# Conv output in four contiguous phases, head transposes at a step's end, conv product one merge iteration later

## The chip, the cores and the metric

The program runs on the eight cores of one Trainium2 chip. Each core computes one half (2048 tokens) of one of four sequences; no core waits for another. The metric is the device time of the slowest core in microseconds, as the median of several runs. A profile shows one execution on one core: TensorE (PE, its weight loads as PEld), VectorE (DVE), ScalarE (ACT), GpSimd (POOL) and SyncE (SP), and the DMA queues that POOL and SP feed.

## What is computed

The reference, cut to the parts around the change (one trunk layer, D = 1024, 8 heads of 128/256, convolution over 31 tokens):

```python
q, k, v, g, glu, gates = _split_proj(u_lat @ w_in + b_in)
o = retention_bidir(rope(q), rope(k), v)              # chunks of 128 tokens
ret = silu(g) * head_norm(o)
y_a = ret @ w_ret_out
za, zb = split(glu)
z = depthwise_conv(za * sigmoid(zb), conv_dw) + conv_dw_b   # width 31
z = silu(layernorm(z, ln_g, ln_b))                    # over the 1024 channels
y_b = z @ w_conv_out + b_conv_out
ga, gb = split(sigmoid(gates))
mix = (ga * y_a + gb * y_b) @ w_mix_out + b_mix_out
h = layernorm(ALPHA * x + gt_m * mix)
out = layernorm(ALPHA * h + gt_f * moe(modulate(h)))  # top-2 of 32 experts
```

## The kernel before

The program is written by hand, one instruction list for each engine, with semaphores; no scheduler moves anything. Each engine runs its list strictly in the order of the code. Between stages stands a fence: every engine drains, and every engine waits for all five.

**Stage 2, the heads (`p2_*`).** 128 steps g = 0..127, sixteen chunks for each of eight heads, after 16 steps of run-in. In step g TensorE makes the scores of chunk g (L704), transposes the normalised output R16 of chunk g-2 (L712, two matmuls against the identity), makes the output of chunk g-1 (L728 to L730, semaphore `p_po`), a state update (L690), the v and g projection of the next head's chunk (L745, eight matmuls of 512 columns, and L746), and in even steps a q or k projection of 512 tokens (L757), in odd ones its rotation (L764). The output of a chunk passes through DVE (L934 and L939 mean and variance, L944 minus mean times silu(g)), POOL (L640, L642: 1/sqrt), ACT (L829, writes R16), PE (L712) and ACT again (L809, `retT`). Scores of step g wait for L944 of chunk g-2 (`v_ot`), since they take its PSUM bank. `retT` is one buffer; when a head is full, SP copies it to HBM, and ACT may not write the next head's first chunk before that copy has landed (`d_retT`). At the end of the stage SP waits for the last copy, then comes the fence.

**Stage 3a, the convolution (`p3a_*`).** After GLU and a transpose, `Z` holds, for each of 32 channel groups g, 32 channels times 4 token phases on the 128 partitions. Nine matmuls of 512 columns (L1067) give the group's output in PSUM: partitions 32q to 32q+31 are output phase q, that is tokens 4n+q. ACT moves phases 0 to 2 to `z2` with the bias (L1107, three instructions of 32x512), DVE moves phase 3 (L1150) and also builds the tap matrices of the group 12 further on (L1116, first 20 groups of this part). `p3a_out` writes tokens in their natural order, so the 512 elements of one instruction lie four elements (8 bytes) apart.

**Stage 3c, LayerNorm and merge (`p3b_*`, `p3c_*`).** 32 iterations, eight tiles j of 128 output channels by four blocks of 512 tokens (order `P3C`: tiles 0 to 3 over all blocks, then tiles 4 to 7). PE makes in each iteration the two gates (L1256, 16 matmuls), the retention product (L1262, 16) and the conv product (L1265, 8); all three need weights of tile j in `WJ[j % 4]`, and L1262 needs `RB`, the block of `retT` that SP loads back from HBM. ACT takes the sigmoids of the gates (L1284, L1285), DVE multiplies and adds (L1303, L1304, L1307, semaphore `v_c`). The gates of iteration `it` wait for the sigmoids of `it-1` and for L1304 of `it-2`, which frees the PSUM banks that `it` uses. LayerNorm of the conv output goes block by block: squares (L1175, one ACT instruction of 4096 elements), sums by matmul (L1167, L1169), mean and 1/std (ACT and DVE), then eight times subtract and multiply on DVE (L1215, L1217) and silu on ACT (L1194). Blocks 0 and 1 are done at the start, block 2 in iteration 3, block 3 in iteration 7 (`P3B_AT`); on ACT and on DVE this work stands ahead of the iteration's own sigmoids and products. Beside all this POOL issues the conversion of the experts' weights to bf16 (`conv_experts`), and SP loads RB of round r when `p_y`, the conv products' semaphore, reaches 4(r-1). POOL loads the weights of tiles 4 to 7 when `p_y` reaches 13 to 16.

Of the kernel before, what the change touches and what calls it, by code (L numbers as in the profile page):

```python
# [644 lines left out]
def p2_sp(K, S, sp):  # L645
# [15 lines left out]
    sp.wait_ge(S("d_retT"), 16 * H)  # L661


def p2_pe(K, S, pe):
# [30 lines left out]
    for g in range(-16, LAST + 2):  # L695
# [10 lines left out]
        if g >= 2:  # L706
            b = g - 2
            pe.wait_ge(S("a_r16"), b + 1)
            if b >= 1:
                pe.wait_ge(S("a_rT"), b)  # L710
            for vt in range(2):
                ins = pe.transpose(K.PSB[0][:, vt * 128:(vt + 1) * 128], K.R16[b % 2][:, vt * 128:(vt + 1) * 128], K.identb)  # L712
            ins.then_inc(S("p_rT"), 1)
# [66 lines left out]
def p2_act(K, S, act):  # L780
# [19 lines left out]
    for g in range(-16, LAST + 2):  # L800
        h, j = g // 16, g % 16
        units = step_units(g)
        if g >= 2:
            b = g - 2
            bh, c = b // 16, b_chunk(b)
            act.wait_ge(S("p_rT"), b + 1)
            if b % 16 == 0 and bh > 0:
                act.wait_ge(S("d_retT"), 16 * bh)
            act.activation(K.retT[:, :, c * 128:(c + 1) * 128], K.PSB[0][:, 0:256].rearrange("p (a b) -> p a b", a=2),  # L809
                           AF.Copy).then_inc(S("a_rT"), 1)  # L810
# [1040 lines left out]
def build_program():  # L1851
# [461 lines left out]
```

## Time and profile before

| | us |
|---|---|
| median of 3 runs (2917.79 to 3019.23) | 2921.9 |
| profiled execution | 2919.4 |
| its span on the slowest core (core 1) | 2918.3 |
| spans of the eight cores | 2866.9 to 2918.3 |
| stage 2 on core 1 | 336 to 1202 |
| stage 3a: projections; convolution | 1205 to 1369; 1369 to 1509 |
| stage 3c, the merge | 1509 to 1897 |
| stage 3d (mix, router) and 4 (experts) | 1897 to 2918 |

Over the span PE is busy 69%, DVE 46%, ACT 34%, POOL 20%. These shares mix stages with different limits, so the change has to be read stage by stage. The stages are separated by fences: what a stage gives or loses passes to the end of the program.

### The profile page before, as it was taken

The page shows a single profiled execution, that of the slowest core. Times are in us where ns is not written, and L with a number is a line of the kernel's source. Part 1 is how long each engine was busy: PE and PEld are TensorE (multiplying, and loading weights), DVE is VectorE, ACT ScalarE, POOL GpSimd, SP SyncE. Part 2 cuts the span into 40 slices and gives each one's busy share as a digit, 9 for nine tenths or more (in the row PEclk, how much of TensorE's full clock was granted, in tenths as well). Part 3 has the DMA queues.
Part 4 walks back from the last instruction along what each step waited for, and adds up shares of the span by engine and source line. Part 5 has one row for each costly group of instructions (what it writes and reads, how often), then busy time and mean ns, then how long its engine had stood idle before and what let it go on. Part 6 is the DMA issues. An engine that isn't in the chain of part 4 may idle for free.

```text
span 2918.3 us, 35425 instructions; the slowest of 8 cores (2866.9 to 2918.3 us)
## 1 busy us (share of the span) xinstructions
PE 2011.8 (69%) x9559; PEld 919.6 (32%) x9559; DVE 1329.5 (46%) x2446; ACT 981.5 (34%) x1870; POOL 578.1 (20%) x939
## 2 busy tenths in 40 slices
PE   4879387777878873598646898947733788777600
PEld 2434133333333331244212343424421344333200
DVE  4954255555555554234625321246673233222376
ACT  2951334433433342223985311113310122111122
POOL 0000123333333323210010020000001334333200
PEclk8989798999888886699868998967756899898855
DMA  8548977878789679849929699342206888988755
GB/s 167 158 93 139 160 86 88 109 100 105 90 107 118 77 96 116 102 52 109 118 53 132 108 126 127 65 125 101 98 33 209 254 267 236 273 272 230 275 209 187
DMA packets 252525, 406.33 MB, mean 139 GB/s; under 512 B 77359, under 2 KB 196811, under 8 KB 246060
## 3 DMA queue, kind: packets, MB, share of 16 engines
q0 software_dynamic: 208496, 297.61, 60.2%
q1 hardware_dynamic: 43838, 106.44, 12.5%
q8 instruction: 87, 1.43, 0.2%
q14 instruction: 104, 0.85, 0.1%
HBM read 587.48 MB, written 169.37 MB: 259 GB/s over the span
## 4 chain that ended last, share of the span: by engine, by line
PE 41%; DMA 18%; DVE 12%; issue 11%; ACT 11%; POOL 3%; POOLq 2%; DVEq 1%; ACTq 0%; SPq 0%
DMA sb_we<-we_s,sb_widx 10%; PE pp_ps L745 6%; PE pp_ps L1736 4%; PE pp_ps L1042 4%; PE pp_ps L757 3%; ACT sb_z L1107 3%; PE pp_ps L1352 3%; PE pp_ps L1256 3%; PE pp_ps L1262 2%; PE pp_ps L1367 2%; POOLq L91 2%; PE pp_ps L1748 2%; DMA sb_rb<-retT_s 2%; PE pp_ps L469 2%; ACT sb_tt L1402 2%
## 5 line engine op out<-in xcount | busy, mean ns | idle before, releaser
L1736 PE MATMUL pp_ps<-sb_we,sb_xt 128*128 128x512 bf16 x1008 | 270.6, 430 | 110.2 <-DMA sb_we<-we_s,sb_widx 109.9
L745 PE MATMUL pp_ps<-sb_wvg,sb_u_own 128*128 128x512 bf16 x1024 | 298.3, 444 | 41.2 <-DMA sb_wq<-w_in 41.1
L1817 DVE TENSOR_TENSOR sb_hb<-sb_sgm,pp_ps 128x512 bf16<-128x512 f32 x63 | 43.3, 687 | 339.7 <-PE pp_ps L1736 309.2
L1736 PEld LDWEIGHTS pp_ps<-sb_we,sb_xt 128*128 128x128 bf16 x1008 | 105.1, 108 | 252.2 <-issue 173.1
L745 PEld LDWEIGHTS pp_ps<-sb_wvg,sb_u_own 128*128 128x128 bf16 x1024 | 108.3, 110 | 178.8 <-issue 102.6
L1781 ACT ACTIVATE sb_sgm<-pp_ps 128x512 f32<-128x512 f32 x63 | 37.6, 597 | 299.8 <-PE pp_ps L1736 294.6
L1107 ACT ACTIVATE sb_z<-pp_ps,sb_cwp 32x512 bf16<-32x512 f32 x96 | 133.4, 1389 | 13.2 <-PE pp_ps L1067 10.8
L1042 PE MATMUL pp_ps<-sb_wvg,sb_u_own 128*128 128x512 bf16 x512 | 124.5, 387 | 11.4 <-DMA sb_bz<-b_in 11.4
L829 ACT ACTIVATE sb_r<-sb_ot,sb_rs 128x256 bf16<-128x256 f32 x128 | 64.9, 507 | 198.7 <-POOL sb_rs L642 198.6
L640 POOL TENSOR_SCALAR sb_rv<-sb_mv 128x1 f32<-128x1 f32 x128 | 28.4, 222 | 496.8 <-DVE sb_mv L939 496.8
L1303 DVE TENSOR_TENSOR sb_ga<-pp_ps,sb_ga 128x512 f32<-128x512 f32 x32 | 22.1, 691 | 226.7 <-PE pp_ps L1265 218.0
L1683 POOL DMA_INDIRECT sb_we<-we_s,sb_widx x63 | 63.1, 1001 | 297.7 <-PE pp_ps L1748 296.6
L1774 ACT ACTIVATE sb_xt<-pp_pse 128x1024 bf16<-128x1024 bf16 x63 | 64.5, 1024 | 166.8 <-PE pp_pse L1724 165.2
L1748 PE MATMUL pp_ps<-sb_we,sb_hT 128*128 128x512 bf16 x504 | 119.0, 379 | 1.2 <-DVE sb_hT L1823 1.2
L1067 PE MATMUL pp_ps<-sb_Z,sb_dg 128*128 128x512 bf16 x288 | 85.5, 458 | 41.1 <-ACT sb_z L1107 33.3
L1808 DVE TENSOR_TENSOR sb_y<-pp_ps,sb_gtf 128x512 f32<-128x512 f32 x126 | 87.0, 691 | 52.5 <-PE pp_ps L1748 50.3
L712 PE MATMUL pp_psb<-sb_cstb,sb_r 128*128 128x128 bf16 x256 | 37.7, 233 | 105.0 <-ACT sb_r L829 104.8
L1284 ACT ACTIVATE sb_ga<-pp_ps,sb_fm 128x512 f32<-128x512 f32 x32 | 22.0, 687 | 229.7 <-PE pp_ps L1256 229.6
L951 DVE CAST sb_vv<-pp_ps 128x256 bf16<-128x256 f32 x128 | 53.8, 420 | 96.2 <-PE pp_ps L746 95.2
L816 ACT ACTIVATE sb_L<-sb_Sl 128x256 bf16<-128x256 f32 x120 | 49.9, 416 | 133.6 <-DVE sb_Sl L903 133.6
L1367 PE MATMUL pp_ps<-sb_wr,sb_tt 128*128 128x36 f32 x256 | 57.0, 404 | 52.7 <-ACT sb_tt L1402 52.7
L924 DVE SCALAR_TENSOR_TENSOR sb_T_<-pp_ps,sb_fm,sb_coso 128x512 f32<-128x512 f32 x64 | 48.0, 751 | 91.0 <-ACT sb_qb L853 91.0
(353 smaller groups left out, 4277.2 us busy)
## 6 DMA issues: line engine op xcount, KB each, us to landing
we_s<-w_exp_gate POOLq DMA_DIRECT2D x32, 1024.0 KB, 24.1
we_s<-w_exp_up POOLq DMA_DIRECT2D x32, 1024.0 KB, 32.3
we_s<-w_exp_down POOLq DMA_DIRECT2D x32, 1024.0 KB, 39.4
sb_rb<-retT_s SPq DMA_DIRECT2D x8, 2048.0 KB, 33.2
sb_yg<-y_s SPq DMA_DIRECT2D x32, 512.0 KB, 6.5
sb_wvg<-w_in POOLq DMA_DIRECT2D x24, 512.0 KB, 19.2
sb_xt<-xa SPq DMA_DIRECT2D x18, 512.0 KB, 4.8
sb_xt<-xo SPq DMA_DIRECT2D x16, 512.0 KB, 4.1
```

The lines of the kernel that those rows point to most:

```text
L745: pe.matmul(pv[:], lhsT=K.u_own[:, k, c * 128:(c + 1) * 128], rhs=W["wvg"][:, k, :], start=(k == 0), stop=False)
L757: ins = pe.matmul(K.PSQ[:], lhsT=wt[:, k, :], rhs=K.u_own[:, k, blk * 512:(blk + 1) * 512], start=(k == 0), stop=(k == 7))
L829: act.activation(K.R16[b % 2][:], K.OT[b % 2][:], AF.Copy, scale=K.RS[b % 2][:, 0:1]).then_inc(S("a_r16"), 1)
L1042: pe.matmul(pz[:], lhsT=K.u_own[:, k, nb * 512:(nb + 1) * 512].rearrange("p (n f) -> p n f", f=4)[:, :, p], rhs=wz[:, k, :], start=(k == 0 ...
L1067: ins = pe.matmul(pc[:], lhsT=K.DG[:, g % DGR, x * 128:(x + 1) * 128], rhs=K.Z[:, g, x:x + ZN], start=(x == 0), stop=(x == 8))
L1107: act.activation(p3a_out(K, g, q), K.PS[g % 6][32 * q:32 * q + 32, :], AF.Identity, bias=K.cwp[32 * q:32 * q + 32, 36 * NG + g:36 * NG + g ...
L1256: ins = pe.matmul(K.PS[4 + q][:], lhsT=W["wg"][:, k, q * 128:(q + 1) * 128], rhs=K.u_own[:, k, bs], start=(k == 0), stop=(k == 7))
L1352: pe.matmul(K.PS[half][:], lhsT=K.comb[:, k, ts_], rhs=K.wmo[:, k, hs], start=(k == 0), stop=False)
L1367: ins = pe.matmul(K.PS[4 + tile % 2][:, 0:36], lhsT=K.T32[tile % 2][:, dt, :], rhs=K.wr32[:, dt, :], start=(dt == 0), stop=(dt == 7))
L1736: ins = pe.matmul(K.PS[j][:], lhsT=X[:, k * 128:(k + 1) * 128], rhs=W[:, j * 4096 + k * 512:j * 4096 + (k + 1) * 512], start=(k == 0), sto ...
L1748: ins = pe.matmul(K.PS[2 + half][:], lhsT=K.HT[i % 2][:, f * 128:(f + 1) * 128], rhs=W[:, c0:c0 + 512], start=(f == 0), stop=(f == 3))
L1808: v.tensor_tensor(K.Y[i % 3][:, half * 512:(half + 1) * 512], K.PS[2 + half][:], K.gtf[:, half * 512:(half + 1) * 512], ALU.mult).then_inc ...
```

## The change

There are three parts. First, `z2` keeps each block's tokens as four runs, one for each phase: an eviction writes 512 neighbouring elements, and the readers (`z2_blk`) take four runs of 128. The square of a block becomes eight ACT instructions of 512 elements. The conv product alone must give tokens in their natural order: its moving operand steps through the four phases, so neighbouring columns lie 512 elements (1024 bytes) apart. Second, in stage 2 the transpose of R16 and its eviction stand at the end of a step on PE and on ACT; the wait for the last copy of `retT` moves behind the fence. Third, in the merge the conv product of an iteration is issued at the end of the next one, and the sums of LayerNorm stand behind the gates of iterations 0, 3 and 7.

```diff
 def p3a_out(K, g, q):
-    return K.z2[32 * g4:32 * g4 + 32, ct, :].rearrange("p (n f) -> p n f", f=4)[:, :, q]
+    return K.z2[32 * g4:32 * g4 + 32, ct, q * ZN:(q + 1) * ZN]
+def z2_blk(K, ct, blk):
+    return K.z2[:, ct, :].rearrange("p (f n) -> p f n", f=4)[:, :, blk * 128:(blk + 1) * 128]
 def p3b_square(K, S, act, blk):
-    act.activation(K.comb[:, :, bs], K.z2[:, :, bs], AF.Square).then_inc(S("a_sq"), 1)
+    for ct in range(8):
+        ins = act.activation(four(K.comb[:, ct, bs]), z2_blk(K, ct, blk), AF.Square)
+    ins.then_inc(S("a_sq"), 1)
 def p3c_pe(K, S, pe):
+    def conv_out(it):
+        j, blk, r = P3C[it]
+        pe.wait_ge(S("a_lnz"), 8 * (blk + 1))
+        for k in range(8):
+            ins = pe.matmul(K.PS[it % 2 * 2 + 1][:], lhsT=K.WJ[j % 4]["wco"][:, k, :],
+                            rhs=z2_blk(K, k, blk).rearrange("p f n -> p n f"), start=(k == 0), stop=(k == 7))
+        ins.then_inc(S("p_y"), 1)
     for it, (j, blk, r) in enumerate(P3C):
-        for sblk in P3B_AT.get(it, ()):
-            p3b_pe(K, S, pe, sblk)
         if blk == 0:
+            if j >= 4 and j % 4 == 0:
+                conv_out(it - 1)
             pe.wait_ge(S("d_wj%d" % (j % 4)), 64 * (j // 4 + 1))
         if it >= 1:
             pe.wait_ge(S("a_g"), 2 * it)
         if it >= 2:
             pe.wait_ge(S("v_c"), 3 * (it - 2) + 2)
         ...
+        for sblk in P3B_AT.get(it, ()):
+            p3b_pe(K, S, pe, sblk)
         ...
-        pe.wait_ge(S("a_lnz"), 8 * (blk + 1))
-        for k in range(8):
-            ins = pe.matmul(K.PS[i2 * 2 + 1][:], lhsT=W["wco"][:, k, :], rhs=K.z2[:, k, bs], start=(k == 0), stop=(k == 7))
-        ins.then_inc(S("p_y"), 1)
+        if it >= 1 and not (it == 16):
+            conv_out(it - 1)
+    conv_out(31)
 def p2_sp(K, S, sp):
-    sp.wait_ge(S("d_retT"), 16 * H)
 def p3a_sp(K, S, sp):
     sp.dma_start(out=K.cwp[:], in_=K.cwp_d).then_inc(S("d_cwp"), 16)
+    sp.wait_ge(S("d_retT"), 16 * H)
```

On PE in stage 2, one odd and one even step in the middle of a head, before (L704 scores, L712 the transposes, L728 to L730 the chunk's output):

```order
L764 MATMUL pp_ps<-sb_qb,sb_cstb 128x512
L704 MATMUL pp_ps<-sb_qT,sb_kT 128x128
L712 MATMUL pp_psb<-sb_cstb,sb_r_0 128x128 x2
L728 MATMUL pp_ps<-sb_vv,sb_sm 128x256
L729 MATMUL pp_ps<-sb_L_0,sb_qf 128x256
L730 MATMUL pp_ps<-sb_S,sb_qbk 128x256
L690 MATMUL pp_ps<-sb_vv,sb_ktf 128x256
L745 MATMUL pp_ps<-sb_wvg,sb_u_own 128x512 x8
L746 MATMUL pp_ps<-sb_bvgb,sb_cstb 128x512
```

and of the changed kernel at the same place (L703 scores, L719 to L721 the chunk's output, L775 the transposes):

```order
L755 MATMUL pp_ps<-sb_qb,sb_cstb 128x512
L775 MATMUL pp_psb<-sb_cstb,sb_r_1 128x128 x2
L703 MATMUL pp_ps<-sb_qT,sb_kT 128x128
L719 MATMUL pp_ps<-sb_vv,sb_sm 128x256
L720 MATMUL pp_ps<-sb_L_0,sb_qf 128x256
L721 MATMUL pp_ps<-sb_S,sb_qbk 128x256
L689 MATMUL pp_ps<-sb_vv,sb_ktf 128x256
L736 MATMUL pp_ps<-sb_wvg,sb_u_own 128x512 x8
L737 MATMUL pp_ps<-sb_bvgb,sb_cstb 128x512
```

The transposes no longer stand between the scores and the output of a chunk; they come at the step's end, by then of the other R16 buffer.

On PE at the start of the merge, before (L1167 and L1169 sums of LayerNorm, L1256 gates, L1262 retention product, L1265 conv product):

```order
L1167 MATMUL pp_ps<-sb_z,sb_cstb 128x512 x8
L1169 MATMUL pp_ps<-sb_comb,sb_cstb 128x512 x8
L1256 MATMUL pp_ps<-sb_u_own,sb_wvg 128x512 x16
L1262 MATMUL pp_ps<-sb_rb,sb_wvg 128x512 x16
L1265 MATMUL pp_ps<-sb_z,sb_wq 128x512 x8
L1256 MATMUL pp_ps<-sb_u_own,sb_wvg 128x512 x16
L1262 MATMUL pp_ps<-sb_rb,sb_wvg 128x512 x16
L1265 MATMUL pp_ps<-sb_z,sb_wq 128x512 x8
```

and of the changed kernel (L1176 and L1178 sums, L1274 gates, L1282 retention product, L1256 now the conv product):

```order
L1274 MATMUL pp_ps<-sb_u_own,sb_wvg 128x512 x16
L1176 MATMUL pp_ps<-sb_z,sb_cstb 128x512 x8
L1178 MATMUL pp_ps<-sb_comb,sb_cstb 128x512 x8
L1282 MATMUL pp_ps<-sb_rb,sb_wvg 128x512 x16
L1274 MATMUL pp_ps<-sb_u_own,sb_wvg 128x512 x16
L1282 MATMUL pp_ps<-sb_rb,sb_wvg 128x512 x16
L1256 MATMUL pp_ps<-sb_z,sb_wq 128x512 x8
L1274 MATMUL pp_ps<-sb_u_own,sb_wgj 128x512 x16
L1282 MATMUL pp_ps<-sb_rb,sb_wro 128x512 x16
L1256 MATMUL pp_ps<-sb_z,sb_wq 128x512 x8
```

The gates of the first iteration stand ahead of the sums, and the first conv product stands behind the second iteration's retention product, directly ahead of the third iteration's gates.

## Rows read from the trace of the kernel before

**Rows 1.** Busy time by stretch: us, PE, PEld, DVE, ACT, POOL, PEclk, DMA share, GB/s
```profile
1369.00:1509.00 140.00, 85.46 (x288) 30.21 (x288) 70.71 (x53) 133.20 (x96) 6.70 (x8) 0.77 0.72 77
1509.00:1897.00 388.00, 311.37 (x1344) 135.37 (x1344) 111.65 (x167) 103.59 (x125) 32.52 (x37) 0.90 0.82 114
```

**Rows 2.** Groups by line, 1369 to 1509: busy us, mean ns | idle before <-releaser
```profile
L1107 ACT ACTIVATE sb_z<-pp_ps,sb_cwp 32x512 bf16<-32x512 f32 x96 | 133.4, 1389 | 13.2 <-PE pp_ps L1067 10.8
L1067 PE MATMUL pp_ps<-sb_Z,sb_dg 128*128 128x512 bf16 x288 | 85.5, 458 | 41.1 <-ACT sb_z L1107 33.3 <-DVE sb_Z L1147 7.8
L1150 DVE TENSOR_SCALAR sb_z<-pp_ps,sb_cwp 32x512 bf16<-32x512 f32 x32 | 43.5, 1360 | 49.2 <-PE pp_ps L1067 48.7
L1116 DVE TENSOR_TENSOR sb_dg<-sb_cwp,sb_cstb 128x1152 bf16<-128x1152 f32 x20 | 27.2, 1358 | 0.6
```

**Rows 3.** The same view, evictions of 512 neighbouring elements, 0 to 1198
```profile
L853 ACT ACTIVATE sb_qb<-pp_ps,sb_fm 128x512 bf16<-128x512 f32 x56 | 38.5, 687 | 9.8 <-PE pp_ps L757 9.8
...
L519 DVE CAST sb_GT<-pp_ps 128x512 bf16<-128x512 f32 x16 | 10.7, 685 | 47.9 <-PE pp_ps L469 47.9
```

**Rows 4.** One line's instructions: PEld with 8-byte and unit step, ns min/median/max
```profile
L1042 PEld LDWEIGHTS pp_ps<-sb_wvg,sb_u_own x512: 111/113/152, 1209.4 to 1358.6; 128*128 128x128 bf16 x171
...
L757 PEld LDWEIGHTS pp_ps<-sb_u_own,sb_wk x256: 95/98/151, 339.7 to 1059.3; 128*128 128x128 bf16 x128
```

**Rows 5.** Groups by line, DVE reduce read with 128-byte and unit step
```profile
L1577 DVE TENSOR_REDUCE sb_rt_off<-sb_rt_Lm 128x32 f32<-128x512 f32 x1 | 1.0, 1007 | 0.1
...
L1532 DVE TENSOR_REDUCE sb_rt_k<-sb_rt_oh 128x16 f32<-128x512 f32 x1 | 0.7, 686 | 0.1
```

**Rows 6.** PE's waits, heads 1-7 (414:1122), then last head: total us, times, longest
```profile
PE pp_psb L712 <- ACT sb_r L829: 79.4, 57, 3.9
...
PE pp_psb L712 <- ACT sb_r L829: 25.4, 15, 7.5
```

**Rows 7.** Timeline, last head: start, duration, engine, instruction [idle before <-releaser]
```profile
1140.17 0.37 PE L728 MATMUL pp_ps<-sb_vv,sb_sm 128*128 128x256 bf16 x1
...
1142.85 0.48 DVE L944 SCALAR_TENSOR_TENSOR sb_ot<-pp_ps,sb_mv,sb_sg 128x256 f32<-128x256 f32 x1 [0.17 <-DVE sb_mv L939]
...
1145.36 0.37 PE L728 MATMUL pp_ps<-sb_vv,sb_sm 128*128 128x256 bf16 x1
```

**Rows 8.** The chain that ended last, at stage 2's end: start, us, what
```profile
1198.60 3.87 DMA retT_s<-sb_retT
```

**Rows 9.** PE's waits in the merge, 1509 to 1900: total us, times, longest
```profile
PE pp_ps L1167 <- ACT sb_comb L1175: 32.0, 2, 25.1
PE pp_ps L1256 <- ACT sb_gb L1285: 25.4, 2, 12.7
PE pp_ps L1262 <- DMA sb_rb<-retT_s: 15.1, 2, 12.0
PE pp_ps L1256 <- DMA sb_wgj<-w_in: 13.3, 2, 7.0
PE pp_ps L1265 <- ACT sb_z L1194: 7.9, 1, 7.9
```

**Rows 10.** Timeline of the merge
```profile
1545.30 3.57 PE L1265 MATMUL pp_ps<-sb_z,sb_wq 128*128 128x512 bf16 x8 [7.95 <-ACT sb_z L1194]
...
1549.04 0.69 DVE L1303 TENSOR_TENSOR sb_ga<-pp_ps,sb_ga 128x512 f32<-128x512 f32 x1 [4.80 <-PE pp_ps L1265]
...
1549.65 0.74 DVE L1304 SCALAR_TENSOR_TENSOR sb_gb<-pp_ps,sb_fm,sb_gb 128x512 f32<-128x512 f32 x1
```

**Rows 11.** PE's timeline: end of a norm block, and two neighbouring iterations
```profile
1576.61 1.89 PE L1169 MATMUL pp_ps<-sb_comb,sb_cstb 128*128 128x512 bf16 x8
...
1599.82 5.60 PE L1256 MATMUL pp_ps<-sb_u_own,sb_wvg 128*128 128x512 bf16 x16 [12.69 <-ACT sb_gb L1285]
...
1672.99 3.62 PE L1256 MATMUL pp_ps<-sb_u_own,sb_wgj 128*128 128x512 bf16 x16
...
1681.63 3.62 PE L1256 MATMUL pp_ps<-sb_u_own,sb_wgj 128*128 128x512 bf16 x16
```

More of the change, by code:

```diff
@@ L705, in p2_pe @@
                       ).then_inc(S("p_sc"), 1)
[L706 to L713, printed above, removed]
         if 1 <= g <= LAST:
@@ L777, in p2_pe @@
             ins.then_inc(S("p_kt"), 1)
+        if g >= 2:
+            b = g - 2
+            pe.wait_ge(S("a_r16"), b + 1)
+            if b >= 1:
+                pe.wait_ge(S("a_rT"), b)
+            for vt in range(2):
+                ins = pe.transpose(K.PSB[0][:, vt * 128:(vt + 1) * 128], K.R16[b % 2][:, vt * 128:(vt + 1) * 128], K.identb)
+            ins.then_inc(S("p_rT"), 1)
 def p2_act(K, S, act):
@@ L802, in p2_act @@
         units = step_units(g)
[L803 to L810, printed above, removed]
         for u in units:
@@ L853, in p2_act @@
             act.activation(K.QB[ri % 2][:], K.PSQ[:], AF.Identity, bias=K.fm[:, bc:bc + 1]).then_inc(S("a_qb"), 1)
+        if g >= 2:
+            b = g - 2
+            bh, c = b // 16, b_chunk(b)
+            act.wait_ge(S("p_rT"), b + 1)
+            if b % 16 == 0 and bh > 0:
+                act.wait_ge(S("d_retT"), 16 * bh)
+            act.activation(K.retT[:, :, c * 128:(c + 1) * 128], K.PSB[0][:, 0:256].rearrange("p (a b) -> p a b", a=2),
+                           AF.Copy).then_inc(S("a_rT"), 1)
 def p2_dve(K, S, v):
@@ L1073, in p3a_out, with four @@
     g4, ct = g % 4, g // 4
-    return K.z2[32 * g4:32 * g4 + 32, ct, :].rearrange("p (n f) -> p n f", f=4)[:, :, q]
+    return K.z2[32 * g4:32 * g4 + 32, ct, q * ZN:(q + 1) * ZN]
+def z2_blk(K, ct, blk):
+    return K.z2[:, ct, :].rearrange("p (f n) -> p f n", f=4)[:, :, blk * 128:(blk + 1) * 128]
+def four(ap):
+    return ap.rearrange("p (f n) -> p f n", f=4)
 def p3a_act(K, S, act):
@@ L1166, in p3b_pe @@
     for ct in range(8):
-        pe.matmul(K.PS6[:], lhsT=K.onesb, rhs=K.z2[:, ct, bs], start=(ct == 0), stop=(ct == 7))
+        pe.matmul(K.PS6[:], lhsT=K.onesb, rhs=z2_blk(K, ct, blk), start=(ct == 0), stop=(ct == 7))
     for ct in range(8):
@@ L1190, in p3b_silu @@
 def p3b_silu(K, S, act, blk):
-    bs = slice(blk * 512, (blk + 1) * 512)
     for ct in range(8):
         act.wait_ge(S("v_ln"), 16 * blk + 2 * ct + 2)
-        act.activation(K.z2[:, ct, bs], K.lnt[ct % 2][:], AF.Silu, bias=K.fm[:, R_LB + ct:R_LB + ct + 1],
+        act.activation(z2_blk(K, ct, blk), four(K.lnt[ct % 2][:]), AF.Silu, bias=K.fm[:, R_LB + ct:R_LB + ct + 1],
                        scale=K.fm[:, R_LG + ct:R_LG + ct + 1]).then_inc(S("a_lnz"), 1)
@@ L1208, in p3b_norm_dve @@
     i2 = blk % 2
-    bs = slice(blk * 512, (blk + 1) * 512)
     v.wait_ge(S("a_var"), 2 * blk + 2)
@@ L1214, in p3b_norm_dve @@
             v.wait_ge(S("a_lnz"), blk * 8 + ct - 1)
-        v.tensor_tensor(tm[:], K.z2[:, ct, bs], K.mean[i2][:], ALU.subtract).then_inc(S("v_ln"), 1)
+        v.tensor_tensor(four(tm[:]), z2_blk(K, ct, blk), four(K.mean[i2][:]), ALU.subtract).then_inc(S("v_ln"), 1)
         v.wait_ge(S("v_ln"), 16 * blk + 2 * ct + 1)
@@ L2046, in build_program @@
         fence(4)
-        S.clear(("fence", "d_conv", "d_wz0", "d_wz1"))
+        S.clear(("fence", "d_conv", "d_wz0", "d_wz1", "d_retT"))
         fence(5)
```

## The prediction

> **What bounds the kernel now.** I read the table of stretches first. The convolution takes 140.0 us with ACT busy 133.2 of them and PE 85.5 at a mean granted clock of 0.77; the merge takes 388 us with PE busy 311 [rows 1]. Then the groups of the convolution: ACT's 96 evictions take 1389 ns each, 133.4 us, and PE's largest releaser there is that eviction, 33.3 us; DVE's 32 take 1360 ns, its tap builds 1358 ns, 20 of them [rows 2]. ACT is the bound: 3 x 1.39 = 4.2 us for each group, 32 groups. In stage 2 the waits of PE show one line that the change moves: the transposes wait for R16 79.4 us in the first seven heads (57 times) and 25.4 us in the last [rows 6]. In the merge PE waits 25.4 us for ACT's sigmoids, 15.1 for RB's loads, 13.3 for weights [rows 9]; else it runs without a gap, an iteration in 1681.63 - 1672.99 = 8.64 us, 40 matmuls of 0.216 us [rows 11]. All of this is PE, ACT or DVE in a fixed order, so each part is costed as a change of that order.
>
> **Evictions, contiguous.** Moving 512 neighbouring fp32 elements from PSUM to bf16 takes ACT 687 ns with a bias, and DVE 685 ns [rows 3]. So ACT needs 3 x 0.69 = 2.06 us for a group. DVE needs 0.69 + 1.36 = 2.05 with a tap build. PE needs 9 x 0.216 = 1.94 at the full clock. Three engines end up within 6% of each other and I take 2.07 us. 32 x 2.07 = 66, plus the first group's matmuls at half clock (9 x 0.43 = 3.9, nothing to evict before they end), plus 1.8 for the second, also slow: 72 us in place of 140. **-68 us.** Bounds: no gain, if the price is not that of the step between elements; -72, if ACT's instructions overlap a little.
>
> **The last copy of retT.** SP's wait of 3.87 us stands alone ahead of the fence [rows 8]; now it lies beside the next stage. **-4 us.**
>
> **Transposes at the step's end.** In the last head the loop is: chunk output, DVE to L944, scores, *wait for R16*, transposes, chunk output. From L728 at 1140.17 to L728 at 1145.36 it takes 5.2 us, and L944 ends at 1143.33 [rows 7]. Without the transposes in between, scores start 0.15 later at 1143.48 and the output 0.1 behind them, 1143.6: the loop is 3.4 us. The rest of the loop (DVE, and scores waiting on it) stays and sets the pace. That step is one of the longer ones: without the longest (7.5, at the head's border) the other 14 waits are 17.9 us, and 0.3 us for the transposes themselves leaves the loop 15 times, so this head gives 17.9 + 4.5 = 22 us. In the other heads, 79.4 us of waits fall away at their place, 1.4 us each; what is late next is L944 for the scores, and ACT's block of k evictions, whose start depends on R16's eviction and comes earlier with it. I count 80% of the waits: 63 us. **-85 us**, between -30 (the wait turns into a wait for L944 in the full heads) and -125 (all waits, and a faster clock behind fewer gaps). The eviction to `retT` moves on ACT past k's and q's evictions, 0.4 us; the wait for the copy at a head's border moves with it and keeps its length. SP and POOL issue what they did; POOL's 1/sqrt comes in the same order.
>
> **The merge, order.** The gates of iteration it need L1304 of it-2. Before, the product that L1304 reads was issued a whole iteration earlier, so there was no wait. Now it is the instruction directly ahead. The chain: PE's last matmul ends at 1545.30 + 3.57 = 1548.87, 0.17 behind its slot; L1303 starts at 1549.04, L1304 ends at 1550.39 [rows 10]; PE sees it 0.15 later. 0.17 + 0.17 + 1.35 + 0.15 = 1.84 us for each iteration from the third on. Queued behind it are the gates, hence the sigmoids; nobody hides it. Six of these 30 fall under longer waits (iterations 3, 4, 8, 18, 19, 24), 24 x 1.84 = +44. Next, the norm of blocks 2 and 3: from the end of the sums at 1578.50 to the gates at 1599.82 the chain of statistics, subtract and silu takes 21.3 us, of which 12.7 were a wait [rows 11]. Now DVE comes to it only behind the previous merge, which waits for the deferred product, and PE has nothing left to do: +9 each, +18. Gone are the wait for the squares in iteration 3 (32.0 - 25.1 = 6.9) and for the first silu (7.9) [rows 9]: -15. New is that DVE works off the norm of block 1 ahead of the merge of iteration 1, and ACT the silu ahead of the sigmoids: I find gates of iteration 3 6.7 us late. The weights of tiles 4 to 7 and RB are requested one iteration later, +8.6, but the weight waits (13.3) and RB waits (15.1) take up about 9 of all this. The squares as eight instructions cost some 1 us, in the start. 44 + 18 - 15 + 7 + 8.6 - 9 = **+53 us**.
>
> **The merge, the conv product's operand.** 256 matmuls now read columns 1024 bytes apart. No row shows a matmul with such a moving operand. From below: weight loads from `u_own` with an 8-byte step take 113 ns for 98 [rows 4], 15 ns for 128 columns, 0.28 us for a matmul of 512 in place of 0.216. From above: DVE reading with a step of 128 bytes takes 1007 ns for 686 [rows 5]; less some 150 ns of fixed time that is 1.67 ns an element, and at this pace a matmul takes 0.855 us. I take twice the duration now, 0.43 us, the geometric middle between 1 and 4 times: 32 x 8 x 0.216 = +55, of which the DMA waits take up 14. **+41 us.** The Trainium skill ("Advanced Engine Details and Errata", Memory Cachelines) says that SBUF has 16-byte lines, that a stream needs two hits on a line for full speed, and that elements on different lines cost; by it this edit loses. By the DVE row the loss is +129 for the product, by the weight load's next to nothing.
>
> **Sum.** Against the profiled execution's 2919.4: -68 - 4 - 85 + 53 + 41 = -63, 2856. The median of the runs is 2.5 above that execution; I say 2857.
>
> **Rivals.**
> *The product reads at full pace* (0.22 to 0.28 us). For it: PE took the 8-byte step of weights with 15%. Then 2919 - 68 - 4 - 85 + 53 = 2815.
> *The product reads at DVE's pace*, 0.855 us: 32 x 5.1 = 163, less 34 under DMA waits, +129: 2944, slower than before. It decides from the point where the sum is zero: 63 + 41 = 104 us for the product, 3.5 us an iteration beyond 14 to 34 absorbed, that is from some 0.7 us a matmul. Against it: another engine, and the weight load's mere 15 ns. By the 16-byte lines of the Trainium skill's "Advanced Engine Details and Errata" (Memory Cachelines) a stepped weight load touches 64 lines, an estimated 107 ns at 1.67 each, near the 113 that the trace shows, which would speak for it.
> *The evictions stay at 1.39 us*, because 32 partitions at different offsets are the price and not the step. ACT and DVE pay nearly the same, 1389 and 1360 ns [rows 2], which points to memory and speaks against it; rows with 32 partitions and unit step are missing. Then 2857 + 68 = 2925, no change. The Trainium skill ("SBUF — State Buffer", "Door 1: The DMA port swizzle") says bf16 may be stepped by up to eight elements for free; by that rule the step of four cost nothing and this rival holds.
> *Stage 2 gives only 30*: L944 or ACT's order is late at once. 2857 + 55 = 2912.
>
> **How the numbers follow.** Chances: the forecast's case 0.35, its own range 2830 to 2900 (product 0.3 to 0.6 us, stage 2 between -60 and -110); full pace 0.29; DVE's pace 0.20; evictions unchanged 0.05; stage 2 giving little 0.11. Below: full pace with stage 2 at its bound, 2815 - 40 = 2775. Above: 2944 and a little of stage 2 lost, 2960. I give 2775 to 2960. A measurement here tells about 2% from no change, 58 us: faster is below 2863. Faster: 0.28 of full pace, 0.22 of the forecast's case, 0.04 of the rest, 0.54. Slower by 2% (above 2980): DVE's pace with stage 2 giving little, or with gates at half clock behind a slow product, 0.11. Same: 0.35.
>
> **What would show it.** Convolution stretch near 72 us, evictions 0.69 us on both engines, PE there above a clock of 0.9. Stage 2 near 780 us, the line of transposes without waits, L944 the main releaser of scores. In the merge: each iteration's gates idle 1.8 us behind L1304's successor; gates of iterations 4 and 8 idle above 20 us; no wait for squares; the pitch of the conv product's matmuls, 0.22, 0.43 or 0.85, decides between forecast and the first two rivals. The merge stretch would be 441, 482 or 570 us. If it stays below 430, the wait for DVE isn't there and the order part is wrong. If ACT's evictions stay above 1.3 us, the first step is wrong.

## The result and the profile after

The changed kernel takes 3034.7 us (median of 4 runs, 3019.5 to 3179.8) against 2924.3 for the kernel before in the same rounds: 1.035 times as long, 95% interval 1.031 to 1.039. In some executions of any of these kernels the cores of one die show a lower granted clock and the time is some per cent longer (the 3179.8 us is one), so every ratio and, from here on, every median is of the other executions: 3029.6 us changed, 2921.9 before, 108 more. The profiled execution is 3038.7 us (core 1), 120.4 longer than that of before. The prediction said 2857 us.

The busy times by stretch answer to [rows 1]: us, then PE, PEld, DVE, ACT, POOL, and the granted clock, the DMA share and GB/s. The first stretch shown is stage 2 from its second head on, then the convolution, then the merge.

```profile
336.00:1116.00 780.00, 600.69 (x2996) 266.08 (x2994) 448.16 (x1103) 309.25 (x769) 279.56 (x606) 0.90 0.89 108
...
1304.00:1377.00 73.00, 64.81 (x288) 28.52 (x288) 51.38 (x52) 65.16 (x96) 6.72 (x8) 0.94 1.14 115
...
1397.00:2020.00 623.00, 515.02 (x1344) 145.72 (x1343) 112.64 (x168) 105.73 (x152) 33.92 (x39) 0.77 0.50 72
```

The convolution has 73 us where it had 140, but the merge 623 where it had 388, with the same 1344 matmuls: PE is busy 515 us with them and no longer 311, at a granted clock of 0.77 and no longer 0.90. The groups by line say which they are. First the evictions (compare [rows 2]), then the merge's matmuls; columns are busy us, mean ns, and the idle time ahead with its releasers.

```profile
L1116 ACT ACTIVATE sb_z<-pp_ps,sb_cwp 32x512 bf16<-32x512 f32 x96 | 65.2, 679 | 13.5 <-PE pp_ps L1067 11.1
...
L1159 DVE TENSOR_SCALAR sb_z<-pp_ps,sb_cwp 32x512 bf16<-32x512 f32 x32 | 24.2, 757 | 13.9 <-PE pp_ps L1067 13.2
```

```profile
L1256 PE MATMUL pp_ps<-sb_z,sb_wq 128*128 128x512 bf16 x128 | 113.2, 1040 | 0.0
L1256 PE MATMUL pp_ps<-sb_z,sb_wco 128*128 128x512 bf16 x128 | 112.9, 1040 | 0.0
L1274 PE MATMUL pp_ps<-sb_u_own,sb_wvg 128*128 128x512 bf16 x256 | 84.1, 501 | 90.1 <-ACT sb_gb L1304 45.4 <-POOLq L91 27.9 <-DVE sb_gb L1323 16.7
L1274 PE MATMUL pp_ps<-sb_u_own,sb_wgj 128*128 128x512 bf16 x256 | 83.2, 496 | 26.8 <-DVE sb_gb L1323 26.8
L1282 PE MATMUL pp_ps<-sb_rb,sb_wvg 128*128 128x512 bf16 x256 | 60.4, 391 | 11.2 <-DMA sb_rb<-retT_s 11.2
```

The evictions fell from 1389 to 679 ns and from 1360 to 757. The conv product (L1256) stands at 226 us for its 256 matmuls. In the kernel before, the same two groups (there L1265) and the gates read:

```profile
L1256 PE MATMUL pp_ps<-sb_u_own,sb_wvg 128*128 128x512 bf16 x256 | 62.8, 402 | 25.4 <-ACT sb_gb L1285 25.4
L1256 PE MATMUL pp_ps<-sb_u_own,sb_wgj 128*128 128x512 bf16 x256 | 62.4, 400 | 13.3 <-DMA sb_wgj<-w_in 13.3
...
L1265 PE MATMUL pp_ps<-sb_z,sb_wq 128*128 128x512 bf16 x128 | 31.9, 394 | 7.9 <-ACT sb_z L1194 7.9
L1265 PE MATMUL pp_ps<-sb_z,sb_wco 128*128 128x512 bf16 x128 | 30.2, 379 | 0.0
```

So the product costs 226.1 - 62.1 = 164 us more, and the gates 167.3 - 125.2 = 42 us more, though nothing about the gates' operands was changed: they stand right behind the slow product. One iteration of the changed kernel in PE's timeline (start, duration, instruction, idle before):

```profile
1889.78 5.04 PE L1274 MATMUL pp_ps<-sb_u_own,sb_wvg 128*128 128x512 bf16 x16 [1.67 <-DVE sb_gb L1323]
1894.65 3.62 PE L1282 MATMUL pp_ps<-sb_rb,sb_wvg 128*128 128x512 bf16 x16
1898.10 7.07 PE L1256 MATMUL pp_ps<-sb_z,sb_wq 128*128 128x512 bf16 x8
1906.85 5.04 PE L1274 MATMUL pp_ps<-sb_u_own,sb_wgj 128*128 128x512 bf16 x16 [1.67 <-DVE sb_gb L1323]
```

From gates to gates it is 17.07 us, where [rows 11] have 8.64. Sixteen matmuls of the gates take 5.04, sixteen of the retention product 3.62: a part of the gates' matmuls runs at the lower of PE's two clock levels (1.2 GHz for 2.4). Eight of the conv product take 7.07. Matmuls overlap, so one eighth of that is not yet what each adds. One of them lasts 1.04 us from its start to its end (ns, min/median/max):

```profile
L1256 PE MATMUL pp_ps<-sb_z,sb_wq x128: 1022/1042/1043, 1436.2 to 1989.5; 128*128 128x512 bf16 x128
```

The other seven add (7.07 - 1.04) / 7 = 0.861 us each, from start to start. That is the pitch to set beside the 0.216 us of before.

The waits of PE hold the rest (total us, times, longest), and the chain that ended last shows what the projections and the merge waited for at their start:

```profile
PE pp_psb L775 <- ACT sb_retT L851: 46.8, 12, 12.2
PE pp_ps L1274 <- ACT sb_gb L1304: 45.4, 2, 22.7
PE pp_ps L1274 <- DVE sb_gb L1323: 43.5, 26, 1.7
...
PE pp_ps L1042 <- DMA sb_bz<-b_in: 32.4, 1, 32.4
...
PE pp_ps L1274 <- POOLq L91: 27.9, 1, 27.9
```

```profile
1110.77 26.87 POOLq L91
...
1333.73 62.92 POOLq L91
```

L91 is the drain with which each engine enters the fence between two stages. GpSimd enters it and comes out 27 us later at stage 2's end, and at 1396.7 behind the convolution, whose last matmul ended at 1369 and whose last eviction ended at 1376. Before, PE waited 11.4 us at the first of these places (1209.47; now 1145.18), so stage 2 is 64.3 us shorter at the start of the projections and 85.3 shorter ahead of the fence. Core 1 is the slowest core and not a typical one. Over all eight cores the wait at the first of these places was 10.4 to 12.4 us and is 22.1 to 32.4, and in the median the projections start 83 us earlier (1204.2 and 1121.2).

### The profile page after: what moved, and what is told of

Same layout as the page of the kernel before. It is cut to its first block, busy times and chain, and to the rows that moved or that the text cites. A ratio compares the mean times of both kernels' runs of the same rounds, so it can differ in the third digit from the quotient of the medians.

```text
span 3038.7 us, 35455 instructions; the slowest of 8 cores (2976.9 to 3038.7 us)
## 1 busy us (share of the span) xinstructions
PE 2153.7 (71%) x9559; PEld 914.7 (30%) x9559; DVE 1301.1 (43%) x2446; ACT 900.8 (30%) x1898; POOL 578.2 (19%) x939
## 4 chain that ended last, share of the span: by engine, by line
PE 44%; DMA 17%; DVE 14%; issue 10%; ACT 6%; POOLq 5%; POOL 3%; DVEq 1%; ACTq 0%; SPq 0%
DMA sb_we<-we_s,sb_widx 10%; PE pp_ps L1256 7%; PE pp_ps L1274 5%; POOLq L91 5%; PE pp_ps L1755 4%; PE pp_ps L1042 4%; PE pp_ps L1282 4%; DMA retT_s<-sb_retT 3%; PE pp_ps L736 3%; PE pp_ps L1371 3%; PE pp_ps L469 2%; PE pp_ps L1767 2%; PE pp_ps L748 2%; PE pp_ps L1386 2%; ACT sb_tt L1421 2%
## 5 line engine op out<-in xcount | busy, mean ns | idle before, releaser
L736 PE MATMUL pp_ps<-sb_wvg,sb_u_own 128*128 128x512 bf16 x1024 | 266.4, 407 | 35.3 <-DMA sb_wq<-w_in 34.6
L1322 DVE TENSOR_TENSOR sb_ga<-pp_ps,sb_ga 128x512 f32<-128x512 f32 x32 | 22.1, 692 | 473.1 <-PE pp_ps L1256 473.1
L1274 PE MATMUL pp_ps<-sb_u_own,sb_wvg 128*128 128x512 bf16 x256 | 84.1, 501 | 90.1 <-ACT sb_gb L1304 45.4
L736 PEld LDWEIGHTS pp_ps<-sb_wvg,sb_u_own 128*128 128x128 bf16 x1024 | 100.9, 103 | 153.7 <-issue 64.1
L1042 PE MATMUL pp_ps<-sb_wvg,sb_u_own 128*128 128x512 bf16 x512 | 123.9, 385 | 32.4 <-DMA sb_bz<-b_in 32.4
L1793 ACT ACTIVATE sb_xt<-pp_pse 128x1024 bf16<-128x1024 bf16 x63 | 64.5, 1024 | 165.9 <-PE pp_pse L1743 162.8
L1256 PE MATMUL pp_ps<-sb_z,sb_wq 128*128 128x512 bf16 x128 | 113.2, 1040 | 0.0
L1256 PE MATMUL pp_ps<-sb_z,sb_wco 128*128 128x512 bf16 x128 | 112.9, 1040 | 0.0
L1274 PE MATMUL pp_ps<-sb_u_own,sb_wgj 128*128 128x512 bf16 x256 | 83.2, 496 | 26.8 <-DVE sb_gb L1323 26.8
L1371 PE MATMUL pp_ps<-sb_wmo,sb_comb 128*128 128x512 bf16 x256 | 90.1, 515 | 0.6 <-DVE sb_fcol L1435 0.4
L1386 PE MATMUL pp_ps<-sb_wr,sb_tt 128*128 128x36 f32 x256 | 50.3, 372 | 52.7 <-ACT sb_tt L1421 52.7
```

What stands on the lines that cost most here:

```text
L736: pe.matmul(pv[:], lhsT=K.u_own[:, k, c * 128:(c + 1) * 128], rhs=W["wvg"][:, k, :], start=(k == 0), stop=False)
L1042: pe.matmul(pz[:], lhsT=K.u_own[:, k, nb * 512:(nb + 1) * 512].rearrange("p (n f) -> p n f", f=4)[:, :, p], rhs=wz[:, k, :], start=(k == 0 ...
L1256: ins = pe.matmul(K.PS[it % 2 * 2 + 1][:], lhsT=K.WJ[j % 4]["wco"][:, k, :], rhs=z2_blk(K, k, blk).rearrange("p f n -> p n f"), start=(k = ...
L1274: ins = pe.matmul(K.PS[4 + q][:], lhsT=W["wg"][:, k, q * 128:(q + 1) * 128], rhs=K.u_own[:, k, bs], start=(k == 0), stop=(k == 7))
L1371: pe.matmul(K.PS[half][:], lhsT=K.comb[:, k, ts_], rhs=K.wmo[:, k, hs], start=(k == 0), stop=False)
L1386: ins = pe.matmul(K.PS[4 + tile % 2][:, 0:36], lhsT=K.T32[tile % 2][:, dt, :], rhs=K.wr32[:, dt, :], start=(dt == 0), stop=(dt == 7))
```

## The experiments

Each group of experiments was run beside the kernel before, on the same chip and in the same rounds. Its medians are 2914.4 us (the first four experiments), 2917.6 (the next four) and 2924.1 (the last two). A ratio is an estimate of its own and can differ by 0.3% from the quotient of the two medians. Only the ratios from 0.966 down and the 1.041 have their whole interval more than 2% from 1; where medians don't separate two kernels, the stretches of their profiles are used. "Median core" means the median over the eight cores of one profiled execution.

**The product reads its four runs as they lie.** In the changed kernel:

```diff
-                            rhs=z2_blk(K, k, blk).rearrange("p f n -> p n f"), start=(k == 0), stop=(k == 7))
+                            rhs=z2_blk(K, k, blk), start=(k == 0), stop=(k == 7))
```

> The changed kernel with one edit: the eight matmuls of the conv product read their block of z2 as four contiguous runs of 128 elements, in the order in which it lies, and no longer element by element with a step of 1024 bytes. What is computed changes with it: the product's columns come out in phase order within a block, and the merge adds them in that order, so its output is not the reference's. Theory A (the operand's step costs the loss): the eight matmuls, 7.07 us per iteration in the trace of the changed kernel, take about 1.9 us again as before the change, which is 5.2 x 32 = 165 us, and the gates behind them (5.0 us for 16) come back toward 3.5 us; the merge goes from 617 us to about 435 us and the kernel to 2850 us (2820 to 2880). Theory B (the deferral of the product by one iteration costs it, through the wait of 1.67 us per iteration and the two waits of 22.7 us): the time stays above 2980 us, because this edit leaves the order alone.

Measured: 2838.0 us, 0.977 of the kernel before (0.962 to 0.991). That is 76 us below the kernel before of its rounds, where the changed kernel was 108 above it in its own, so the step costs 184 us. Its groups:

```profile
L1256 PE MATMUL pp_ps<-sb_z,sb_wq 128*128 128x512 bf16 x128 | 30.2, 379 | 0.0
L1256 PE MATMUL pp_ps<-sb_z,sb_wco 128*128 128x512 bf16 x128 | 29.9, 379 | 0.0
```

```profile
1784.43 3.61 PE L1274 MATMUL pp_ps<-sb_u_own,sb_wvg 128*128 128x512 bf16 x15 [1.67 <-DVE sb_gb L1323]
1787.88 3.62 PE L1282 MATMUL pp_ps<-sb_rb,sb_wvg 128*128 128x512 bf16 x16
1791.33 1.89 PE L1256 MATMUL pp_ps<-sb_z,sb_wq 128*128 128x512 bf16 x8
1794.89 3.61 PE L1274 MATMUL pp_ps<-sb_u_own,sb_wgj 128*128 128x512 bf16 x16 [1.67 <-DVE sb_gb L1323]
```

One operand carries the loss: product 1.89 and no longer 7.07, gates 3.61 and no longer 5.04, and the wait for DVE unchanged. 166 us of product and 42 of clock, less 26 of waits that come back (8 for L1304, 18 for weights), make 182 by the profiles. Theory B is out as the main cause. The output differs from the reference's, as the expectation says, so this run only prices the operand.

**The third part alone**, in the kernel before: the product an iteration later, z2 in natural order.

```diff
+        ins.then_inc(S("p_g"), 1)
+        for sblk in P3B_AT.get(it, ()):
+            p3b_pe(K, S, pe, sblk)
...
+        if it >= 1 and not (it == 16):
+            conv_out(it - 1)
```

> The kernel before, with only the third part of the change: the merge issues the conv product one iteration later and the statistics' matmuls behind the gates; z2 keeps its natural order. Theory A (the deferral costs the wait for VectorE's last sum, 1.84 us in 26 iterations, and more at the norms): 2925 + 48 = about 2970 us (2955 to 2990). Theory B (without the strided operand the wait is hidden, since the iteration is bound by TensorE's streaming and not by the chain of the merge): 2925 us, within 10.

Measured: 2972.7 us, 1.020 (1.011 to 1.029), so +58. Its waits have the lines that the prediction named:

```profile
PE pp_ps L1265 <- ACT sb_gb L1295: 53.1, 3, 22.7
...
PE pp_ps L1265 <- DVE sb_gb L1314: 40.1, 24, 1.7
```

**Price by step.** The changed kernel; from iteration 12 on the product reads z2 with another step in each iteration:

```diff
+    return K.z2[:, ct, blk * 512:(blk + 1) * 512].rearrange("p (g f n) -> p g n f", f=4, n=s)
```

> A price list of the operand's step. The changed kernel, in which the conv product of iterations 12 to 21, and again of 22 to 31, reads z2 with a step between neighbouring elements of 2, 4, 8, 16, 32, 64, 128, 256, 512 and 1024 bytes, one step for the eight matmuls of an iteration, always 512 elements in groups of four; earlier iterations read four contiguous runs. The product then has its columns in another order, and at some steps other elements, so its output is not the reference's. Theory A (each element costs by how many fall into one fetch, and beyond some step each is a fetch of its own): the eight matmuls take 1.8 us at 2 bytes, more at each doubling, and reach 6.9 us at a middle step, after which they stay there. Theory B (only far steps cost, where neighbours lie in different lines of 1024 bytes or so): 1.8 us up to 256 bytes, then a jump at 512 or 1024. The whole run's time says little, since it mixes them: between 2850 and 2950 us.

Measured: 3032.7 us in a single run, beyond the expected 2850 to 2950, with a granted clock of 0.73 to 0.77 on all cores over the whole program. So only its matmuls are used, not its time. Iterations 22 to 31, with steps of 2, 4, 8, 16, 32, 64, 128 and 256 bytes in this order, then 512 and 1024 together:

```profile
1852.13 2.27 PE L1269 MATMUL pp_ps<-sb_z,sb_wco 128*128 128x512 bf16 x8
...
1864.47 2.27 PE L1269 MATMUL pp_ps<-sb_z,sb_wco 128*128 128x512 bf16 x8
...
1876.81 2.35 PE L1269 MATMUL pp_ps<-sb_z,sb_wq 128*128 128x512 bf16 x8
...
1889.21 7.20 PE L1269 MATMUL pp_ps<-sb_z,sb_wq 128*128 128x512 bf16 x8
...
1908.63 7.21 PE L1269 MATMUL pp_ps<-sb_z,sb_wco 128*128 128x512 bf16 x8
...
1927.15 7.02 PE L1269 MATMUL pp_ps<-sb_z,sb_wco 128*128 128x512 bf16 x8
...
1946.30 7.08 PE L1269 MATMUL pp_ps<-sb_z,sb_wq 128*128 128x512 bf16 x8
...
1964.69 7.08 PE L1269 MATMUL pp_ps<-sb_z,sb_wq 128*128 128x512 bf16 x8
...
1983.88 13.99 PE L1269 MATMUL pp_ps<-sb_z,sb_wco 128*128 128x512 bf16 x16
```

Neither theory fits: it is one jump, from 2.35 us at 8 bytes to 7.20 at 16, and flat on both sides. In iterations 12 to 21, which have the same steps, 512 and 1024 bytes stand apart and take 7.08 each. The 2.27 us of the contiguous product are the clock: over 1852 to 1885 the granted clock was 0.81, and the sixteen matmuls of the retention product took 4.38 us where the changed kernel had 3.62. The slow reads don't follow the clock. They take the same 7.0 to 7.2 us here at a granted clock of 0.67 (1889 to 1990) as in the changed kernel at 0.77 (7.07). Beyond the jump an element costs 0.861 us / 512 = 1.68 ns, which is the 1.67 ns that the prediction worked out for DVE's strided read. The Trainium skill ("Advanced Engine Details and Errata", Memory Cachelines) gives SBUF lines of 16 bytes and wants two hits on a line. A step of 8 bytes has two and one of 16 has one, and the jump of this run lies between the two.

**The reordering in the activation.** Now a version that keeps the reference's result: the activation behind the norm, 32 instructions, reads its fp32 tile in natural order, and the product's 256 matmuls read runs.

```diff
-        act.activation(z2_blk(K, ct, blk), four(K.lnt[ct % 2][:]), AF.Silu,
+        act.activation(z2_blk(K, ct, blk).rearrange("p g (m f) -> p g m f", f=4),
+                       K.lnt[ct % 2][:].rearrange("p (f g m) -> p g m f", f=4, g=4), AF.Silu,
```

> The changed kernel with the reordering moved to where it happens once: the activation after the norm (32 in all) reads its fp32 tile in natural order, with a step of 512 bytes, and writes its block of z2 so that the four runs hold natural order; the conv product (256 matmuls) reads the four runs as they lie. The evictions stay contiguous, the transposes and the deferral stay. Theory A (ScalarE's read of a strided fp32 tile costs as its contiguous one, 0.69 us): as the run with the four runs, about 2850 us, within 10 of it. Theory B (it costs ScalarE as much more as the strided bf16 write of the evictions did, 0.7 us each): 32 x 0.7 = 22 us of ScalarE, of which the 16 at iterations 3 and 7 lie on the chain, so 10 us more than that run.

Measured: 2867.1 us (the median of two, 2860.9 and 2873.3), 29 more than the version that only reads runs. The activation is slower:

```profile
L1204 ACT ACTIVATE sb_z<-sb_lnt,sb_fm 128x512 bf16<-128x512 f32 x32 | 40.5, 1277 | 5.8 <-DVE sb_lnt L1227 4.4
```

It was 811 ns, so the strided read costs ACT 0.47 us, between the theories. PE's waits for L1305 are 58.0 us, 4.5 more than with the plain runs. The product waits 5.8 us once for the last silu. Of the 29 us these waits explain some 10. On the median core the stretch from the convolution's last matmul to the mix grows by 14 (503 to 517); the slowest core also reached the projections 17 us later, and this run changes nothing ahead of them. So the price is some 10 to 15 us, against 184.

**The second part alone**, in the kernel before (the diff of the two blocks is that of the change).

> The kernel before, with only the second part of the change: the heads' output transposes and their copies stand at the end of a step, and the wait for the last store of retT stands in the next stage. Theory A (stage 2 loses the 85 us, but its end then finds the GpSimd queue's transfers still under way, and the fence waits 27 us for them, as in the trace of the changed kernel): 2925 - 85 + 27 = 2867 us (2850 to 2885), with TensorE's wait at the start of the projections near 27 us. Theory B (the fence's wait in the changed kernel comes from something else, and does not follow from stage 2's shorter time): 2840 us.

Measured: 2822.2 us (the median of two, 2818.6 and 2825.8), 95 less than the kernel before. The fence's wait is there:

```profile
PE pp_ps L1042 <- DMA sb_bz<-b_in: 23.2, 1, 23.2
```

The same wait in the kernel before; in the changed one it was 32.4:

```profile
PE pp_ps L1042 <- DMA sb_bz<-b_in: 11.4, 1, 11.4
```

It doubled, and it did so on every core but one (16.5 to 23.7 us; 10.4 to 12.4 before). So a shorter stage 2 brings the wait, with nothing else changed, as Theory A says. Theory A's time, 2850 to 2885, is missed all the same: the projections start 92 us earlier on the median core in spite of the longer wait, so stage 2 itself gave about 103 us and not 85.

**Three experts' conversions moved** out of stage 2 (two) and the convolution (one), behind the stores of the stage after the merge. The base is the run with the reordering in the activation.

```diff
-        if g % 7 == 4 and g < LAST:
+        if g % 7 == 4 and g < 115:
...
-    for ex in range(EX_P2 + 3, EX_P2 + 5):
+    for ex in range(EX_P2 + 3, EX_P2 + 4):
...
+        if tile >= 7:
+            conv_third(K, S, pool, NE - 3 + (tile - 7) // 3, (tile - 7) % 3)
```

> The changed kernel with the reordering in the activation (as in the run of that name), and three of the experts' weight conversions moved: two out of the end of stage 2 and one out of the convolution, into the stage after the merge, as nine single transfers, one behind each of the last tiles' stores. Nothing else. Theory A (both fences wait for GpSimd because its transfer queue still holds conversions, about 20 us each): the waits at the start of the projections (27.2 us) and of the merge (27.1 us) go down to the 5 to 10 us that a fence takes by itself, which is 35 to 40 us; 2815 us (2795 to 2840) where the run without the move had 2873 in its profile and the one with the four runs a median of 2852. Theory B (the transfers only move, and the stage that gets them grows by as much, because its own stores queue behind them): 2850 to 2880 us.

Measured: 2810.4 us, 0.966 (0.959 to 0.973), 57 less than its base. Both fences' waits are down:

```profile
PE pp_ps L1052 <- DMA sb_bz<-b_in: 10.2, 1, 10.2
...
PE pp_ps L1285 <- ACTq L91: 7.6, 1, 7.6
```

Against the base run's 27.2 and 27.1 us that is 17 and 19.5 less, and it holds on all eight cores (7.1 to 10.2 and 7.4 to 7.7 us). The waits explain 36 of the 57 us. From the first instruction of the mix to the end the median core takes 974 us, against 970 in the base run, so the stage after the merge took the nine transfers at little cost. No other engine's work was changed: both fences waited for transfers that GpSimd's queue still had to move.

**The product back in its own iteration**, on top of that.

```diff
-        if it >= 1 and not (it == 16):
-            conv_out(it - 1)
+        pe.wait_ge(S("a_lnz"), 8 * (blk + 1))
+        for k in range(8):
+            ins = pe.matmul(K.PS[i2 * 2 + 1][:], lhsT=W["wco"][:, k, :], rhs=z2_blk(K, k, blk), start=(k == 0), stop=(k == 7))
```

> The run with the moved conversions, and the conv product back in its place before the change, in its own iteration. Theory A (the deferral costs 48 us, as it did alone in the kernel before): 48 us less than the run with the moved conversions, 2770 us. Theory B (with z2 in four runs the product in its own iteration waits for the activation, or the merge is then bound by its transfers): less than 20 us of difference.

Measured: 2765.5 us, 0.947 (0.939 to 0.955), 45 us less, where the deferral alone cost 58 in the kernel before. On the median core the stretch from the convolution to the mix changes by 60 and by 58 us, so the deferral costs about the same in either kernel.

**retT stored in three pieces per head**, on top of that.

```diff
+    for n, (j0, j1) in enumerate(((0, 8), (8, 14), (14, 16))):
+        sp.wait_ge(S("a_rT"), 16 * h + j1)
```

> The run before this one, and retT stored in three pieces per head (chunks 0 to 7, 8 to 13, 14 and 15 in the order in which they are made) in place of one, so that the first copy of the next head waits only for the last small piece. Theory A (the wait of ScalarE for the store of retT at seven head borders, 63 us in the trace of the changed kernel, is the transfer of 1 MB itself, and stands on the chain): it falls to 2 to 3 us each, the borders lose 6 us each, and the kernel 30 to 45 us, 2735 us. Theory B (the wait is the queue's latency behind the conversions, whatever the size, or another wait takes its place): within 10 us of the run before.

Measured: 2751.7 us, 0.943 (0.940 to 0.946), 14 less, with overlapping intervals. The diff is cut to its main lines. ACT's wait at the borders, of the run before this one and of this one:

```profile
ACT sb_retT L861 <- DMA retT_s<-sb_retT: 56.9, 7, 12.6
```

```profile
ACT sb_retT L867 <- DMA retT_s<-sb_retT: 46.2, 7, 8.1
```

6.6 us each for a piece an eighth of the size, not 2 to 3: Theory A is wrong, most of it is not the size. Whether the pieces shortened the wait at all is not shown by these two lines, which are of the slowest cores: over the eight cores it was 26.6 to 56.9 us without the pieces and 15.0 to 46.2 with them. What makes up the wait (the queues' other transfers, or fixed latency) stays open. This is the fastest version, and it has the reference's result.

**The first part alone**, with the product's step, and then with the reordering in the activation; both in the kernel before, the transposes and the product in their old places.

> The kernel before, with only the first part of the change: the convolution's evictions write contiguous runs, and everything behind reads z2 phase by phase, the conv product with its step of 1024 bytes among it, in its own iteration. Theory A (the three parts add up): the conv stage gives 68 us, the fence behind it takes back some 20, and the product's step costs what the run with the four runs took away, 182 us; 2925 - 68 + 20 + 182 = 3059 us (3035 to 3075). Theory B (the step costs much only together with the deferral, where the gates stand right behind the product and run at half the clock): below 3000 us.

> The same kernel with the reordering in the activation, so that the product reads four runs: contiguous evictions alone, without a strided product, without the deferral and with the transposes in their old place. Theory A (the conv stage gives 68 us and the fence behind it waits for the GpSimd queue, whose transfers are as many as before): 2925 - 68 + 20 = 2877 us (2862 to 2892). Theory B (the conversions have gone by then, since stage 2 is as long as before; the fence takes nothing back): 2857 us.

Measured: 3040.1 us, 1.041 (1.030 to 1.053), which is 116 more than the kernel before, and 2877.7 us, 0.983 (0.972 to 0.994), 46 less. Both lie in the ranges of Theory A. The step costs 162 us between the two, in a comparison where the second pays for the reordering. The groups of the first have the same price without the deferral, the gates included, though no wait for DVE stands ahead of them:

```profile
L1274 PE MATMUL pp_ps<-sb_z,sb_wq 128*128 128x512 bf16 x128 | 113.2, 1040 | 5.9 <-ACT sb_z L1204 5.9
...
L1265 PE MATMUL pp_ps<-sb_u_own,sb_wvg 128*128 128x512 bf16 x256 | 82.8, 496 | 15.0 <-ACT sb_gb L1294 15.0
```

And the second shows the fence behind a fast convolution even where stage 2 is as long as before:

```profile
ACT sb_comb L1185 <- POOLq L91: 22.4, 1, 22.4
```

## Why the prediction was wrong

Wrong in sign: 2857 forecast, 3035 measured, beyond the 2960 of the range. (Its own sum, 2856 and 2.5 for the median, gives 2859; the slip changes nothing.) Step by step:

- **Evictions, contiguous, -68.** Right: 140 us became 72 (from 1304.15 to the last eviction at 1376.1), with 679 ns on ACT where 690 was taken. The rival that held the step of four to be free is refuted by the same row.
- **Transposes, -85, and the last copy, -4.** The size is right: 85.3 us ahead of the fence on core 1, some 96 on the median core, 103 in the run with this part alone. PE has no wait for R16 left, and L943 is the releaser that stayed, as named. One detail is wrong: the wait for the copy at a head's border did not keep its length. ACT waited 33.1 us for it on core 1 before and 63.3 after, and PE now waits 46.8 us at L775, most of it there. These are in the 85.3, so that core 1's figure meets the forecast so closely is in part luck.
- **The merge's order, +53.** Right: +58 alone, -45 when undone in another kernel. The 1.84 us are 1.67 of idle time and the rest of the pipeline's end, 24 to 26 times; the gates of iterations 4 and 8 wait 22.7 us each.
- **The conv product's operand, +41.** This is the step that failed. The mechanism was named and its two ends were bounded; the price chosen between them, 0.43 us for a matmul, was a geometric middle that no row spoke for. It is 0.861 from start to start, the upper end (0.855 from DVE's strided read) within 1%. The lower end came from weight loads with a step of 8 bytes, which lie on the free side of a jump between 8 and 16 bytes; it bounded nothing for 1024. The product costs 164 us more, where 55 were forecast, and it slows the gates behind it by 42 us, for which the sum had no term.
- **The rival at DVE's pace, 2944 and 0.20,** had the mechanism and the price, and was still 91 us short: 42 us for the gates at a lower clock (the prediction names them only among the ways to be slower by 2%), 8 us because it counted 34 us as absorbed by waits where 26 were, and 41 us at the two fences. The reading that spoke for it, 64 lines at 1.67 ns for the 113 ns of a weight load, is not borne out, though: at this price eight matmuls with a step of 8 bytes would touch 256 lines each and take 8 x 256 x 1.67 ns = 3.4 us, and they took 2.35. What remains is that DVE's row was the only one with a step beyond 8 bytes, and it had the price.
- **"SP and POOL issue what they did."** True, and the second failure: they issue as much in less time. The fences took back 21 us of stage 2's gain and about 20 of the convolution's. The trace of before had it, in the last column but one of stage 2's row:

```profile
336.00:1198.00 862.00, 644.05 (x3008) 275.38 (x3006) 457.06 (x1104) 325.07 (x768) 279.46 (x606) 0.86 0.80 100
```

  A DMA share of 0.80 over 862 us is 0.88 over 780, where the changed kernel shows 0.89. That the rest is waited for in the drain is what the run with the moved conversions shows, where the waits fell with the transfers.

With sizes from the profiles and the runs the sum is -68 + 20 - 85 + 21 + 58 + 182 = +128, against 120.4 between the two profiled executions. The last two terms are 240, and the merge's stretch grew by 235 (388 to 623). The 182 come from a comparison with the changed kernel itself, so this sum is no independent test. The three parts measured alone are one: +116 for the first, -95 for the second and +58 for the third are +79, where the whole is +108. So the parts add up only to within 29 us. By the median cores 20 of these are in place: stage 2 gives 92 us alone and 83 in the whole, and the stretch from the convolution to the mix grows by 161 and 58 alone, but by 230 in the whole. Why, the runs do not show.

## What to carry to other kernels

When a layout is changed so that a writer becomes contiguous, count the reads: 128 evictions were relieved and 256 matmuls were burdened. Keep TensorE's moving bf16 operand at a step of at most 8 bytes. Take an unknown price from the row whose access is nearest to the new one, not from a middle between rows. And put a reordering into the instruction that passes over the data once. Before shortening a stage, look at what its DMA queues carry to its end, since the fence behind it waits for them.

## What the runs showed of the hardware

- TensorE's bf16 moving operand: 1.89 us for eight 512-column matmuls with unit step at the full clock. In one execution at a lower clock they took 2.27, 2.27 and 2.35 at steps of 2, 4 and 8 bytes, and 7.0 to 7.2 at every step from 16 to 1024 bytes. Beyond the jump it is 1.68 ns an element, at granted clocks of 0.77 and 0.67 alike.
- The engines differ in this: ACT and DVE paid 1389 and 1360 ns for 679 and 757 when they *wrote* bf16 with a step of 8 bytes, which costs TensorE almost nothing to *read*. So the Trainium skill's rule of up to eight bf16 elements ("SBUF — State Buffer", Door 1: The DMA port swizzle) holds for neither: TensorE's price is full at eight elements, and these writes pay at four already.
- ACT reading fp32 with a step of 512 bytes took 1277 ns for 811.
- The granted clock follows the slow operand: 0.77 over the merge where it was 0.90, with the gates behind it at 5.04 us for 3.62, though PE's busy share rose from 0.80 to 0.83. Without the step it came back to 0.89, with the same idle 1.67 us ahead of the gates, so that idle time is not the cause.
- GpSimd's drain at a fence waits for transfers that its queue still has to move: PE waited 27.2 and 27.1 us, and 10.2 and 7.6 with three of the experts' conversions moved behind the fences.
